# Keys and values first, three of the first transfers on ScalarE's queue, 13 warm-up matmuls

### What does this kernel compute?

```python
S, D, M, HEADS, FF, TAPS = 2048, 1024, 256, 4, 4096, 31      # tokens, width, memory tokens, ...
h = rmsnorm(x, mix_norm_w)
q, k, v, g, a, b = split(h @ w_in, 6 x 512 columns)
q, k = rotary(q, positions), rotary(k, positions) * 128 ** -0.5
# retention over all tokens, both directions, per head: y_n = sum_m gamma^|n - m| (q_n . k_m) v_m
y_ret = silu(g) * groupnorm(y)
# 31-tap depthwise convolution
y_conv = silu(layernorm(conv(a * sigmoid(b)) + conv_b))
x = x + concat(y_ret, y_conv) @ w_out
x = x + cross_attention(rmsnorm(x), rmsnorm(mem))            # 4 heads, 256 memory tokens
x = x + relu(rmsnorm(x) @ w_ff1) ** 2 @ w_ff2
return rmsnorm(x, final_norm_w)
```

### What was edited?

Keys and values of the own tokens and of the first two chunks are now computed together, straight after the warm-up, from eight tiles that are put ahead of all others (KV0); these tiles are loaded a second time, as KV, for the twelve chunks that remain. Queries and gates follow, then the convolution's inputs with the states of the two chunks inside them. ScalarE issues the first half of the first tile, the first slice of the two chunks and the table on its own queue, and at the end one of the last two stores. The warm-up has 13 matmuls instead of 20. VectorE makes the rotary tables, masks and weights earlier. Beside this, the last piece of the output is 256 columns instead of 512 with a PSUM bank of its own, the last part of the attention's output is handed over in three steps instead of two, the turn of the rows waits for three of the four halves before it goes on, and the convolution's taps end one chunk later.

```diff
+
+KV0, QG, AB, KV, XK, WO, XV_A, XQ, XV_B, XO, MLP = 0, 8, 16, 24, 32, 40, 48, 52, 60, 64, 72
+N_TILES = 136
 SLOTS = 10
 MIX_ORDER = (4, 5, 6, 7, 0, 1, 2, 3)
 
...
+        k_own = view(own_reg, 2 * KT * W + 1024 + CT * W + 384, TT, R)
...
+        STATE_BANK = (5, 6, 4, 5)
...
 
-        CONV_TAPS_UNTIL = 6
-        LAST_PIECES = ((0, 0, 512), (0, 512, 1024), (1, 0, 512), (1, 512, 1024))
+        CONV_TAPS_UNTIL = 7
+        LAST_PIECES = ((0, 0, 512), (0, 512, 1024), (1, 0, 512), (1, 512, 768), (1, 768, 1024))
+        LAST_BANK = UP_BANK[(SUB - 2) % 2][0]
         LAST_CUT = ((0, 512), (512, 1024)), ((0, 384), (384, 1024))
...
+            def load_two(k):
+                sp.dma_start(two_raw[:, k, :], d["xt_two"][:, k, :]).then_inc(xth_in[k], 16)
...
-            sp.dma_start(wraw[:, 0, 0:512], d["tiles"][0][:, 0:512]).then_inc(w_first, 16)
             sp.dma_start(wraw[:, 0, 512:1024], d["tiles"][0][:, 512:1024]).then_inc(w_full[0], 16)
             for k in range(1, KT):
                 load_xth(k)
-                load_tile(QG + k)
-                if k == 1:
-                    sp.dma_start(table[:, :], d["table"]).then_inc(cols_in, 16)
-            load_tile(AB)
-            load_tile(AB + 1)
+                load_two(k)
+                load_tile(KV0 + k)
             for t in range(TT):
                 sp.dma_start(res[:, t, :], d["x_own"][t * P:(t + 1) * P, :]).then_inc(x_own_in, 16)
             sp.dma_start(edge_rows, d["x_edge"]).then_inc(edge_in, 16)
-            for i in range(AB + 2, KV + 2):
-                load_tile(i)
-            load_chunk(0)
+            load_tile(QG)
+            load_tile(QG + 1)
             sp.wait_ge(own_sq, TT + 1)
             load_rows(0)
-            for i in range(KV + 2, XK):
+            load_tile(QG + 2)
+            load_tile(QG + 3)
+            load_rows(1)
+            for i in range(QG + 4, KV + 2):
                 load_tile(i)
-            load_chunk(1)
-            load_tile(XK)
-            load_tile(XK + 1)
-            for r in range(RC):
-                if r >= 2:
+            load_chunk(2)
+            load_chunk(3)
+            load_rows(2)
+            for i in range(KV + 2, XK + 2):
+                load_tile(i)
+            for r in range(2, RC):
+                if r >= 4:
                     load_chunk(r)
-                if r:
+                if r >= 3:
                     load_rows(r)
...
-            for t in range(TT):
-                for c, ready in enumerate((x3_act, x3_dve)):
-                    sp.wait_ge(ready, t + 1)
-                    cut = slice(*LAST_CUT[t][c])
-                    sp.dma_start(out[t * P:(t + 1) * P, cut], final[:, t, cut]).then_inc(stored, 16)
+            for t, c, ready in ((0, 0, x3_act), (0, 1, x3_dve), (1, 1, x3_dve)):
+                sp.wait_ge(ready, t + 1)
+                cut = slice(*LAST_CUT[t][c])
+                sp.dma_start(out[t * P:(t + 1) * P, cut], final[:, t, cut]).then_inc(stored, 16)
...
-            for _ in range(20):
+            for _ in range(13):
...
+            def opening_keys_values():
+
+
+
+                banks = ((4, 5), (6, 7), (0, 1), (2, 3))
+
+                def high(k, n):
+                    return two_hi[:, k, P * n:P * (n + 1)] if n < 2 else own_hi(k, n - 2)
+
+                def low(k, n):
+                    return two_lo[:, k, P * n:P * (n + 1)] if n < 2 else own_lo(k, n - 2)
+
+                def product(k, n, c, x, w, last=False):
+                    return mm(ps[:, banks[n][c], :], x(k, n), w[:, (KV0 + k) % SLOTS, 512 * c:512 * c + 512],
+                              start=(k == 0 and x is high and w is whi), stop=last)
+
+                for c in range(2):
+                    pe.wait_ge(w_hi, c + 1)
+                    product(0, 2, c, high, whi)
+                    product(0, 3, c, high, whi)
+                    pe.wait_ge(xth_l, 1)
+                    product(0, 2, c, low, whi)
+                    product(0, 3, c, low, whi)
+                    pe.wait_ge(two_l, 1)
+                    for n in range(2):
+                        product(0, n, c, high, whi)
+                        product(0, n, c, low, whi)
+                for c in range(2):
+                    pe.wait_ge(w_lo, c + 1)
+                    for n in range(4):
+                        ins = product(0, n, c, high, wlo)
+                ins.then_inc(w_used, 1)
+                for k in range(1, KT - 2):
+                    pe.wait_ge(w_hi, HI_COUNT[KV0 + k + 1])
+                    for n in (2, 3, 0, 1):
+                        if n == 2:
+                            pe.wait_ge(xth_l, k + 1)
+                        if n == 0:
+                            pe.wait_ge(two_l, k + 1)
+                        for x in (high, low):
+                            for c in range(2):
+                                product(k, n, c, x, whi)
+                    lo_ready(KV0 + k)
+                    for n in range(4):
+                        for c in range(2):
+                            ins = product(k, n, c, high, wlo)
+                    ins.then_inc(w_used, 1)
+                pe.wait_ge(w_hi, HI_COUNT[KV0 + KT])
+                lo_ready(KV0 + KT - 1)
+                pe.wait_ge(xth_l, KT)
+                pe.wait_ge(two_l, KT)
+                for n in range(4):
+                    for k in range(KT - 2, KT):
+                        for x in (high, low):
+                            for c in range(2):
+                                product(k, n, c, x, whi)
+                        for c in range(2):
+                            ins = product(k, n, c, high, wlo, k == KT - 1)
+                        if n == 3:
+                            ins.then_inc(w_used, 1)
+                        elif k == KT - 1:
+                            ins.then_inc(kv_mm, 1)
+
+            opening_keys_values()
+            pe.wait_ge(rope_t, 6)
+            pe.wait_ge(v_ev, 2)
+            for k in range(KT):
+                tokens_by_columns(QG + k, [k], (4, 6, 5, 7), own_hi, own_lo, 2, k == 0, k == KT - 1)
 
...
+            def chunk_state(r):
+
+                bank = STATE_BANK[r % 2 if r < 2 else 2 + r % 2]
+                if r < 2:
+                    pe.wait_ge(rope_out, r + 1)
+                    pe.wait_ge(v_ev, r + 1)
+                    pe.wait_ge(q_ev, TT)
+                    pe.wait_ge(g_ev, 1)
+                else:
+                    pe.wait_ge(rope_out, r + 5)
+                    pe.wait_ge(v_ev, r + 3)
+                    if r < 4:
+                        pe.wait_ge(qk_lo, 4)
+                    else:
+                        pe.wait_ge(s_upd, 2 * (r - 1))
+                for h in range(HEADS):
+                    cut = slice(HD * h, HD * (h + 1))
+                    ins = pe.matmul(ps[:, bank, cut], k_rot[r % 2][:, cut], v_w[r % 2][:, cut], start=True, stop=True)
+                ins.then_inc(kvp_mm, 1)
+
             for p in range(2):
-                if p == 1:
+                if p == 0:
+                    pe.wait_ge(rope_t, 12)
+                    pe.wait_ge(v_ev, 4)
+                else:
                     pe.wait_ge(q_ev, TT)
                     pe.wait_ge(g_ev, TT)
                     pe.wait_ge(row_ev, 1)
+                    pe.wait_ge(s_upd, 4)
                 for j in range(4):
+                    if p == 0 and j == 2:
+                        chunk_state(0)
+                        chunk_state(1)
                     if p == 0 and j == 3:
                         turn_rms()
                     columns_by_tokens(AB + 4 * p + j, j, ABB[p], lambda k: xth_hi[:, k, :], lambda k: xth_lo[:, k, :], W)
 
...
             def keys_values(j):
 
                 pair = 2 * (j % 2)
-                pe.wait_ge(rope_t, 3 * j + 3)
-                pe.wait_ge(v_ev, j - 1)
-                pe.wait_ge(xc_l, j - 1)
+                if j < 6:
+                    pe.wait_ge(ab_a, 2)
+                    pe.wait_ge(ab_b, 2)
+                else:
+                    pe.wait_ge(rope_t, 3 * j + 3)
+                    pe.wait_ge(v_ev, j - 1)
+                pe.wait_ge(xc_l, j - 3)
                 for k in range(KT):
                     s = (KV + k) % SLOTS
+                    if j == 4:
+                        pe.wait_ge(w_hi, HI_COUNT[KV + k + 1])
+                        lo_ready(KV + k)
                     high, low = xc_hi[j % 2][:, k, :], xc_lo[j % 2][:, k, :]
...
             def turn_rows(ready, banks, turned):
 
-                for b in range(4):
-                    pe.wait_ge(ready, 2 if b < 2 else 4)
-                    for a in range(2):
-                        for t in range(TT):
-                            k = 2 * b + a
-                            ins = pe.transpose(ps[:, banks[b], a * T + t * P:a * T + (t + 1) * P], res[:, t, k * P:(k + 1) * P], ident[:, :])
-                    ins.then_inc(turned, 1)
+
+                def turn(k, t):
```

(163 more changed lines are left out.)

382 lines of the change are left out of this document (157 added, 225 removed).

### What did one profiled run look like?

The page is one execution under the profiler, slowest core; times in us unless marked ns, Lnnn a source line. Parts: engine busy times, 40 slices in busy tenths (PEclk is TensorE's granted clock), DMA queues, the critical chain, the costliest instruction groups (busy, mean ns, idle before and its releaser), DMA issues.

```text
span 581.2 us, 8208 instructions; the slowest of 8 cores (580.5 to 581.2 us)
## 1 busy us (share of the span) xinstructions
PE 573.1 (99%) x3304; PEld 500.7 (86%) x3304; DVE 412.1 (71%) x616; ACT 267.5 (46%) x412; POOL 221.2 (38%) x120
## 2 busy tenths in 40 slices
PE   9999999999999999999999999999999999999995
PEld 8799888888888888899988998889998988988974
DVE  3979848999999533755963777546786595695673
ACT  4788644111122212735352865445647156165253
POOL 3400055322224433249581033200753462471553
PEclk9999999999999999999999999999999999999998
DMA  8998302222432243495285543455666666666501
GB/s 231 329 339 258 103 1 72 73 73 74 109 108 73 74 145 99 136 266 188 81 284 179 180 147 117 138 151 175 184 186 191 187 191 186 181 187 189 168 1 72
DMA packets 25716, 89.03 MB, mean 153 GB/s; under 512 B 2864, under 2 KB 4144, under 8 KB 25552
## 3 DMA queue, kind: packets, MB, share of 16 engines
q1 hardware_dynamic: 25680, 88.52, 49.7%
HBM read 87.46 MB, written 1.05 MB: 152 GB/s over the span
## 4 chain that ended last, share of the span: by engine, by line
PE 95%; DVE 2%; DMA 1%; POOL 0%; issue 0%; SPq 0%; POOLq 0%; ACT 0%; DVEq 0%
PE ps L606 18%; PE ps L477 18%; PE ps L484 9%; PE ps L608 9%; PE ps L883 5%; PE ps L890 5%; PE ps L884 5%; PE ps L497 4%; PE ps L503 4%; PE ps L498 4%; PE ps L575 3%; PE ps L625 2%; PE ps L827 2%; PE ps L579 1%; DMA wraw<-in_tiles 1%; DVE wraw_r L1204 1%
## 5 line engine op out<-in xcount | busy, mean ns | idle before, releaser
L441 POOL TENSOR_TENSOR wraw_r<-wraw,whi 128x1024 fp32r<-128x1024 f32 x48 | 127.3, 2671 | 163.1 <-ACT whi L929 163.1
L606 PE MATMUL ps<-whi,chunk_reg_r 128*128 128x512 f32 x448 | 123.8, 398 | 0.0
L606 PEld LDWEIGHTS ps<-whi,chunk_reg_r 128*128 128x128 f32 x448 | 83.1, 188 | 19.4
L1204 DVE SCALAR_TENSOR_TENSOR wraw_r<-wraw,table,whi 128x512 fp32r<-128x512 f32 x80 | 91.9, 1214 | 4.8 <-ACT whi L929 4.7
L608 PE MATMUL ps<-wraw_r,chunk_reg_r 128*128 128x512 f32 x224 | 70.4, 395 | 0.0
L929 ACT ACTIVATE whi<-wraw 128x1024 fp32r<-128x1024 f32 x64 | 65.2, 1054 | 9.6 <-DMA wraw<-in_tiles 9.6
L989 ACT ACTIVATE chunk_reg_r<-chunk_reg 128x1024 fp32r<-128x1024 f32 x14 | 14.8, 1058 | 106.8 <-DMA chunk_reg<-in_xt_rest 106.8
L884 PE MATMUL ps<-rope_reg_r,whi 128*128 128x256 f32 x256 | 62.1, 281 | 0.0
L883 PE MATMUL ps<-rope_reg_r,whi 128*128 128x256 f32 x256 | 62.0, 281 | 0.0
L395 POOL TENSOR_TENSOR rope_reg<-rope_reg 128x512 f32<-128x512 f32 x16 | 20.7, 1295 | 98.8 <-DVE rope_reg L1330 98.8
L477 PE MATMUL ps<-whi,chunk_reg_r 128*128 128x512 f32 x224 | 56.8, 395 | 0.0
(11 more groups left out here) (273 smaller groups left out, 1110.2 us busy)
## 6 DMA issues: line engine op xcount, KB each, us to landing
wraw<-in_tiles SPq DMA_DIRECT2D x127, 512.0 KB, 4.6
chunk_reg<-in_xt_rest SPq DMA_DIRECT2D x14, 512.0 KB, 5.3
rope_reg<-in_x_rest SPq DMA_DIRECT2D x14, 512.0 KB, 6.1
res<-in_x_own SPq DMA_DIRECT2D x2, 512.0 KB, 14.7
own_reg<-in_mem_t SPq DMA_DIRECT2D x1, 1024.0 KB, 8.8
rope_reg<-in_mem SPq DMA_DIRECT2D x2, 512.0 KB, 3.4
own_reg<-in_xt_halo SPq DMA_DIRECT2D x7, 144.0 KB, 8.9
wraw<-in_tiles SPq DMA_DIRECT2D x2, 256.0 KB, 4.9
```

The source lines that it names most:

```text
L441: pool.tensor_tensor(wlo[:, s, :], wraw[:, s, :], whi[:, s, :], ALU.subtract).then_inc(w_lo_pool, 1)
L606: mm(ps[:, pair + c, :], x, whi[:, s, 512 * c:512 * c + 512], start=(k == 0 and opening), stop=False)
L1204: dve.scalar_tensor_tensor(out=wlo[:, s, cut], in0=wraw[:, s, cut], scalar=norm_col(c), in1=whi[:, s, cut], op0=ALU.mult, op1=ALU.subtract ...
```

### What were the times without the change?

| what | before |
|---|---|
| time, median of 3 runs | 583.37 us (583.33 to 583.42) |
| profiled execution: its own time, its span | 583.02 us, 581.2 us |
| TensorE busy | 573.1 us (99%) |
| VectorE, ScalarE, GpSimd busy | 412.1, 267.5, 221.2 us |
| share of TensorE in the chain that ended last | 95% |
| DMA | 89.03 MB |

### What was expected?

TensorE was taken to bound the kernel. From 583.4 us: opening -2.3, later second tile +0.4, waits -0.7, tail -0.9, reloaded tiles +1.0, giving 580.9 us, range 579.6 to 582.8.

### What happened to the run time?

Slower: a run takes 2.2% more time than it did.

The changed kernel takes 596.18 us (595.59 to 596.41), the kernel before 583.38 us; the ratio is 1.0217, with an interval of 1.0205 to 1.0228. The profiled execution took 595.59 us, its span is 593.7 us on core 3.
The page of the changed kernel: span, busy time of each engine, and the chain that ended last.

A forecast was written before the change was run, and what follows sets the result against it.

The forecast's parts named there:

- TensorE's waits of under a microsecond: Between TensorE's first useful product and its last: the profile lists under a microsecond of waits, so TensorE bounds the kernel.
- opening, waits and tail: The only three places that can pay: before the first useful product, TensorE's listed waits, and behind the last matmul.
- the sum: Whole kernel: 583.4 - 2.3 + 0.4 - 0.7 - 0.9 + 1.0 = 580.9 us.
- the reloaded tiles' low parts: Eight tiles loaded and split twice: low parts stand behind gates and turns, VectorE nearly full; 1 us of loss.
- The strongest way to be slower: Ahead of the queries: masks, tables and weights 5 us late on VectorE or ScalarE, TensorE stands, 585 us.
- a small chance: Whole kernel: chance of 0.07 for slower, against 0.80 for faster by over 0.2% and 0.13 for within it.
- The forecast gain of 2.3 us: Opening: 13 warm-up matmuls instead of 20 move the first useful product from 8.52 to about 6.2 us.
- The cost, 0.4 us for tiles that come later: Opening: the second tile comes later because more bytes go ahead of it; an estimated 0.4 us given back.
- a forecast of 0.9: Behind the last matmul: shorter last piece, addition and square, and last two stores on two queues, together about 0.9 us.
- the last turn's wait: Turn of the rows, now in three steps: should lose most of its 0.5 us.
- the wait of 0.3 for a low part in the opening: Opening: TensorE's 0.3 us wait for a low part goes.

### Why was the prediction wrong?

The prediction was 580.9 us, 2.5 us faster; the kernel takes 596.18 us, 12.8 us slower.

**The main cause is the new order on TensorE.** With the new warm-up, queues, tail and turn, and the old order kept, the kernel took 583.84 us against 583.84: a ratio of 1.0003. With the order, and the loads that it brings, TensorE has four new waits; on the slowest core 4.8 us ahead of the queries, 1.5 in the first tile, 3.3 and 1.7 at the entry of the later chunks, and another 2.8 us go to products at half clock behind the longest wait. What the reload of eight tiles costs without the new order was not tried.

- *Before, keys and values of the own tokens were a cover.* They held TensorE for 22 us (58.3 to 80.7) between the convolution's inputs and the chunks, and needed nothing from VectorE's gates. VectorE finished gates, turns and low parts behind them, and even stood idle for 6.9 us there. The change moves this work to the front. Now the chunks follow the gates at once, and VectorE is busy for 27.86 of the 28 us from 112 to 140, with TensorE waiting for it and for GpSimd.
- *At the front, the chunks make a new dependence.* The queries need the chunks' banks, and the chunks are read out only when own rows' squares, tables, masks and row weights are made. When the row weights alone were made later, this wait (up to 5.8 us) was gone on all eight cores. The time fell by only 2.2 us, to 593.98, as other cores and the first tile then set it.
- *At the entry of the chunks, VectorE and GpSimd slow each other.* There the four low parts of reloaded tiles took 3.52 and 3.50 us in pairs, beside GpSimd's additions, where a pair alone takes 2.48. These two delays, 2.1 us in all, are more than the 1.7 us that TensorE waits for those low parts. So part of the price may be this meeting and not the length of the work; no run took the two apart. Late transfers are an unlikely cause there: the stretch from the entry to the third chunk takes 32.0 us on all eight cores, though they come to it up to 7.9 us apart.

**The step that failed** was to take TensorE's waits of under a microsecond as a property of the kernel, so that only opening, waits and tail could change. They were a property of the old order. In the sum, the wait ahead of the queries and the half clock behind it, 7.6 us on the slowest core, stood at nothing. The prediction did see that the reloaded tiles' low parts would stand behind gates and turns with VectorE nearly full, and took 1 us off; measured were 1.7 us for those low parts and 3.3 for the low part of a chunk, which it did not count at all.

**The strongest way to be slower came true, but is only part of the loss.** It said that masks, tables and weights might be done up to 5 us late ahead of the queries, for 585 us. That wait came to 4.8 us on the slowest core and 5.8 on another, but to nothing on a core that was as much as 11.0 us slower than before. It was given a small chance, though the trace of the kernel before could have priced the chain: squares, tables and masks on ScalarE, one after another, behind the load of the own rows, which now come behind the two chunks' slices too (on the slowest core ScalarE began on them at 36.08 us, and at 29.19 on the same core before). And it had no price for the half clock, 2.8 us, nor for the two waits at the chunks.

**The opening.** The forecast gain of 2.3 us was about twice too large. It was worked out from the one core whose warm-up was the longest: 20 matmuls took 6.21 to 7.67 us by core, 13 took 4.50 to 5.92. The first useful product came 1.2 us earlier in the mean of the eight cores, and between 2.4 us earlier and 0.4 later on single ones. That the slowest cores of the two runs lie 2.15 us apart (8.52 and 6.37) is luck. The cost, 0.4 us for tiles that come later, was placed in the second tile; it came in the first, where TensorE waited for 0.7 to 3.0 us by core, mostly for the first slice of the two chunks, with half clock behind it on three cores. In the old order too, the earlier start was given back, on the slowest core as two waits of about 1 us and one of 1.3 for tiles that hadn't landed: the shorter warm-up alone gained nothing there.

**Tail and turn.** The tail became 0.3 to 0.7 us shorter by core, against a forecast of 0.9, the last turn's wait fell from 0.5 to 0.2, and the wait of 0.3 for a low part in the opening went. These steps held, with a smaller gain than forecast.

**What stays open.** In the first tile the wait differs from core to core and from run to run. It is mostly a wait for a slice that lands late, but why it lands later on some cores was not tried apart. No order of the helpers was found that hides gates, turns and low parts: low parts moved ahead gave 598.23 us, with the row weights later as well 593.78, and with the taps moved too (and 20 warm-ups) 596.59. In each of these, operations of VectorE and GpSimd met and took a multiple of their time: two low parts on VectorE 5.6 us and not 2.48, and with the taps moved one low part on GpSimd 12.58 us and not 2.52. So the waits moved, but whether an order that keeps the two apart would hide the work was not tried. With the row weights later, the own products first, most of the convolution's taps left out and four low parts on GpSimd the kernel took 589.75 us. There the slowest core's waits are 1.5 in the first tile, 1.9 for a low part and 1.8 for the turn, and the granted clock falls behind the first and the last.

### What carries over to other kernels?

Before a stage is moved on the busiest engine, write down what the other engines do under it: 99% busy says that the present order hides them, not that they have room. A wait of some microseconds is priced with the slow products behind it (here 4.8 and 2.8 us), and on eight cores, mending the slowest core gains only as far as the next one: a wait of 4.8 us on the slowest core, removed from all, gave 2.2. Where a helper engine is full at one place, another order here moved the wait, and so did giving its work to another helper (a chunk's wait of 3.0 us went, and waits of 1.9 and 1.8 for the other helper came). Look at which operations then run side by side: a low part of 2.5 us took 12.6 beside a run of taps.

### What did the runs show of the hardware?

On the slowest core TensorE had worked without a listed wait from 9 to 53.1 us; behind its wait of 4.8 us the granted clock was still 0.50, the lower level of 1.2 GHz, from 58 to 62 us, and 1.00 again from 66 on. The Trainium skill, "TensorE: Matmul & The Clock Gate", section "What's actually happening", says that the throttled state is the default and activity releases it; the rows agree, since the clock fell in a wait and came back under steady products. Not every wait cost the clock: behind a chunk's wait of 2.95 us core 3 kept 1.00, and behind one of 2.98 core 0 fell to 0.50.

VectorE's operations on two operands from SBUF are slower while GpSimd works (timeline of the changed kernel, core 3, below). In the changed kernel 18 taps took 12.13 us beside two groups of GpSimd operations, of 4.92 and 2.52 us, and in the kernel before 18 took 7.80 with GpSimd beside them for only 0.8 us; two low parts took 3.52 us beside GpSimd, 2.48 alone. GpSimd suffers too: its addition took 2.27 us there and 1.30 elsewhere. In the run with the small taps two multiplications with an operand in PSUM still took 0.81 us beside GpSimd's low parts, and the next two, with both operands in SBUF, 5.02.

```profile
115.48 3.52 DVE L1293 SCALAR_TENSOR_TENSOR wraw_r<-wraw,first,whi 128x1024 fp32r<-128x1024 f32 x2
...
115.64 2.27 POOL L406 TENSOR_TENSOR own_reg<-rope_reg 128x512 f32<-128x512 f32 x1 [2.55 <-DVE rope_reg L1346]
...
134.86 1.30 POOL L406 TENSOR_TENSOR rope_reg<-rope_reg 128x512 f32<-128x512 f32 x1 [12.25 <-DVE rope_reg L1346]
...
137.62 12.13 DVE L1472 SCALAR_TENSOR_TENSOR acc_reg<-own_reg,table,acc_reg 128x256 f32<-128x256 f32 x18
```

The Trainium skill, "SBUF — State Buffer", section "Terms", says that the two engines share a port pair which one holds for a whole instruction, so that the other blocks; the lengths on both sides agree with that.

Cores that did the same within 0.7 us of each other lay 7.2 us apart in one execution after the change (586.5 to 593.7), for identical programs. That small differences in landing show once TensorE has to wait for transfers fits the waits for the first slice (0.5 to 3.0 us by core), but was not tried by itself.
